# Merged prompt and paged attention of a hybrid decoder: eleven page slots instead of eight, one key page and one value page in turn in the load queue

## The diff under test

The layout of the tiles is changed so that there are 5 K slots (all in `mix`) and 6 V slots (five in `ring`, one in `mix`). Room for this comes from keeping one `z` and one `qz` (the laid-out queries) instead of two. The queue alternates single pages, K page n and V page n-18. V pages are weighed one per call. PE, DVE and ACT get another order within a step: on PE `turn(v)` and `sample_scores` come ahead of `turn_output`; on DVE page 0 is turned at the start of an even step, pages 1 and 2 after the pair's maxima, pages 3, 4, 5 at the start of the odd step and 6, 7 after its maxima; the reciprocals come after these turns; on ACT the exp over `z` comes ahead of the pair's exp. The pages that are loaded early wait for the store of the prompt's keys through a semaphore of its own, `k_out`.

```diff
-        zs = [part(F3, ZN), part(F3 + ZN, ZN)]
+        z = part(F3, ZN)
...
-        K_SLOTS, V_SLOTS, K_MIX = 4, 4, 3
-        assert F4 + K_MIX * D <= 17664 and (K_SLOTS - K_MIX + V_SLOTS) * D <= RING * KF2 * P
+        F4 = F3 + ZN
+        K_SLOTS, V_SLOTS, MIX_SLOTS, K_EARLY = 5, 6, 6, 3
+        assert F4 + MIX_SLOTS * D <= 17664 and (K_SLOTS + V_SLOTS - MIX_SLOTS) * D <= RING * KF2 * P
+        assert F4 + (K_SLOTS - K_EARLY) * D >= F3 + PT * D
         ring_flat = ring[:].rearrange("p r n -> p (r n)")
         def k_page(n):
-            r = n % K_SLOTS
-            return part(F4 + r * D, D) if r < K_MIX else ring_flat[:, 0:D]
+            return part(F4 + (n + K_SLOTS - K_EARLY) % K_SLOTS * D, D)
         def v_page(n):
-            r = n % V_SLOTS + 1
-            return ring_flat[:, r * D:(r + 1) * D]
+            r = n % V_SLOTS - 1
+            return ring_flat[:, r * D:(r + 1) * D] if r >= 0 else part(F4 + K_SLOTS * D, D)
...
-        V_BEHIND = NPAGES
+        V_BEHIND = NPAGES + 2
...
-                for n in range(K_MIX):
+                for n in range(K_EARLY):
...
-                for n in range(K_MIX, GR):
-                    load_page("k", n)
-                for n in range(GR, PAGES + V_BEHIND, GR):
-                    for g in range(GR):
-                        if n < PAGES:
-                            load_page("k", n + g)
-                    for g in range(GR):
-                        if n >= V_BEHIND:
-                            load_page("v", n + g - V_BEHIND)
+                sp.wait_ge(k_out, 16 * (PT + 1))
+                for n in range(K_EARLY, PAGES + V_BEHIND):
+                    if n < PAGES:
+                        load_page("k", n)
+                    if n >= V_BEHIND:
+                        load_page("v", n - V_BEHIND)
...
-                    query_blocks(0)
-                    query_blocks(1)
-                    for b in range(2, DB):
-                        pool.wait_ge(ksc_full, HALVES * (b - 1))
+                    for b in range(DB):
+                        if b:
+                            pool.wait_ge(ksc_full, HALVES * b)
...
                 for s in range(STEPS):
                     v, pair = s - LAG, s < PAIR_STEPS
-                    if 0 < s <= PAIR_STEPS:
-                        turn_output(s - 1)
                     if v >= 0:
                         turn(v)
                     if s % 2 == 0 and 2 <= s <= 2 * DB * HALVES:
                         sample_scores(s // 2 - 1)
+                    if 0 < s <= PAIR_STEPS:
+                        turn_output(s - 1)
                     if pair:
                         scores_of_pair(s)
                     if v >= 0:
                         weigh(v, 0)
+                        weigh(v, 1)
                     if pair:
-                        turn_pair(s)
+                        turn_item(2 * s)
                     if v > 0 and v % GR == 0:
                         output(v // GR - 1)
                     if v >= 0:
-                        weigh(v, 1)
+                        weigh(v, 2)
+                    if pair:
+                        turn_item(2 * s + 1)
+                    if v >= 0:
+                        weigh(v, 3)
                     if pair:
                         values_of_pair(s)
...
+                    if more:
+                        turn_pages(G, (3, 4, 5) if s % 2 else (0,))
                     if scored:
                         b, half = (G - 1) // HALVES, (G - 1) % HALVES
-                        z = zs[b % 2]
                         dve.wait_ge(ksc_out, G)
-                        step(dve.tensor_reduce(mx[:, b % 2, half:half + 1], z[:, half * KG * PAGE:(half + 1) * KG * PAGE],
-                                               AX.X, ALU.max))
+                        step(dve.tensor_reduce(mx[:, half:half + 1], z[:, half * KG * PAGE:(half + 1) * KG * PAGE], AX.X,
+                                               ALU.max))
                         if half == HALVES - 1:
-                            step(dve.tensor_reduce(mx[:, b % 2, HALVES:HALVES + 1], z[:, KEYS:ZN], AX.X, ALU.max))
+                            step(dve.tensor_reduce(mx[:, HALVES:HALVES + 1], z[:, KEYS:ZN], AX.X, ALU.max))
                             stepped()
-                            dve.tensor_reduce(nmx[:, b % 2:b % 2 + 1], mx[:, b % 2, :], AX.X, ALU.max, negate=True)\
-                               .then_inc(nmx_done, 1)
-                    elif more:
-                        turn_pages(G, (4, 5))
+                            dve.tensor_reduce(nmx[:, b % 2:b % 2 + 1], mx, AX.X, ALU.max, negate=True).then_inc(nmx_done, 1)
                     if pair:
                         for x in range(2):
                             n = item(2 * s + x)[2]
                             dve.wait_ge(sc_full, 2 * s + x + 1)
                             dve.tensor_reduce(nmax[:, x:x + 1], acc[:, 6 + x, 0:n], AX.X, ALU.max, negate=True)\
                                .then_inc(pmax_done, 1)
+                    if v > 0 and v % GR == 0:
+                        output(v // GR - 1)
+                    if more:
+                        turn_pages(G, (6, 7) if s % 2 else (1, 2))
+                    if pair:
                         for x in range(2):
                             dve.wait_ge(pexp_done, 2 * s + x + 1)
                             dve.reciprocal(rsum[:, x:x + 1], rsum[:, x:x + 1]).then_inc(rinv_done, 1)
-                    if more:
-                        turn_pages(G, (6, 7) if s % 2 else (0, 1, 2, 3))
                     if v >= 0 and v % GR == GR - 1:
                         b = v // GR
                         dve.wait_ge(zexp_done, b + 1)
...
                         dve.wait_ge(v_used, NPAGES * (b + 1))
                         dve.tensor_scalar(orow, acc[:, 5, 0:256], ssum[:, b % 2:b % 2 + 1], None, ALU.mult)\
                            .then_inc(orow_done, 1)
-                    if v > 0 and v % GR == 0:
-                        output(v // GR - 1)
...
-                act.wait_ge(nat_out, 16 * (PT + 1))
+                act.wait_ge(k_out, 16 * (PT + 1))
                 for s in range(STEPS):
                     v, pair = s - LAG, s < PAIR_STEPS
-                    if 0 < s <= PAIR_STEPS:
-                        q, h, n = item(2 * s - 2)
-                        act.wait_ge(ob_full, s)
-                        act.activation(big[:, h // 2, q * P:(q + 1) * P], acc[:, 6, 0:P], ACT.Copy).then_inc(ob_out, 1)
                     if v >= 0:
                         if v % GR == 0:
                             act.wait_ge(pn_full, v // GR + 1)
...
                     if scored:
                         G = s // 2 - 1
                         b, half = G // HALVES, G % HALVES
-                        z, NK = zs[b % 2], KG * 32
+                        NK = KG * 32
                         act.wait_ge(ksc_full, G + 1)
-                        if b >= 2 and half == 0:
-                            act.wait_ge(pt_full, GR * (b - 1))
+                        if b >= 1:
+                            act.wait_ge(pt_full, GR * (b - 1) + GR // HALVES * (half + 1))
                         if half == HALVES - 1:
                             act.activation(z[:, KEYS:ZN], acc[:, 1, NK:NK + NS], ACT.Copy)
                         act.activation(z[:, half * KG * PAGE:(half + 1) * KG * PAGE]
                                        .rearrange("p (g a s) -> p a g s", g=KG, a=GR),
                                        acc[:, 0:GR, 0:NK].rearrange("p a (g s) -> p a g s", g=KG), ACT.Copy)\
                            .then_inc(ksc_out, 1)
+                    if 0 < s <= PAIR_STEPS:
+                        q, h, n = item(2 * s - 2)
+                        act.wait_ge(ob_full, s)
+                        act.activation(big[:, h // 2, q * P:(q + 1) * P], acc[:, 6, 0:P], ACT.Copy).then_inc(ob_out, 1)
+                    if scored and half == HALVES - 1:
+                        act.wait_ge(nmx_done, b + 1)
+                        act.wait_ge(ksc_out, G + 1)
+                        act.activation(z, z, ACT.Exp, bias=nmx[:, b % 2:b % 2 + 1],
+                                       accum_out=ssum[:, b % 2:b % 2 + 1]).then_inc(zexp_done, 1)
                     if pair:
                         for x in range(2):
                             n = item(2 * s + x)[2]
...
                             n = item(2 * s + x)[2]
                             act.wait_ge(tr_full, 2 * s + x + 1)
                             act.activation(pT[:, x, 0:n], acc[:, 6 + x, 0:n], ACT.Copy).then_inc(tr_out, 1)
-                    if scored and half == HALVES - 1:
-                        act.wait_ge(nmx_done, b + 1)
-                        act.wait_ge(ksc_out, G + 1)
-                        act.activation(z, z, ACT.Exp, bias=nmx[:, b % 2:b % 2 + 1],
-                                       accum_out=ssum[:, b % 2:b % 2 + 1]).then_inc(zexp_done, 1)
-                    if pair:
                         for x in range(2):
```

(51 more changed lines are left out.)

12 lines of the change are left out of this document (5 added, 7 removed).

## What the kernel has to compute

```
# prompt, per block of 128 queries and per head (16 heads of 64)
logits = q @ k.T * scale + cum_q - cum_k ; causal mask ; p = softmax(logits) ; o = p @ v
# samples: b = 8 sequences, n = 4 new tokens
k_past = k_pool[page_table]      # 16 pages x (128 keys, 16 heads, 64)
v_past = v_pool[page_table]
logits = q @ [k_past, k_new].T * scale + suffix - suffix_new ; mask
p = softmax(logits) ; o = p @ [v_past, v_new]
return o @ wo, k, v, logf
```

## Where the time went without the edit

| | us |
|---|---|
| median of 3 runs | 3813.32 (3807.95 to 3815.68) |
| profiled execution, its own time | 3804.49 |
| its span | 3802.9 |
| the 37 steps of the merged loop, within the span | about 1097 to 1661 |
| mean granted clock of TensorE, whole span | 0.892 |

### Its profile

The page is one execution under the profiler, slowest core; times in us unless marked ns, Lnnn a source line. Parts: engine busy times, 40 slices in busy tenths (PEclk is TensorE's granted clock), DMA queues, the critical chain, the costliest instruction groups (busy, mean ns, idle before and its releaser), DMA issues.

```text
span 3802.9 us, 65339 instructions
## 1 busy us (share of the span) xinstructions
PE 3273.4 (86%) x27579; PEld 2975.6 (78%) x27579; DVE 1608.9 (42%) x2086; ACT 974.7 (26%) x1423; POOL 245.3 (6%) x331
## 2 busy tenths in 40 slices
PE   7998899998977788888999865279999799889997
PEld 6897799988854455567999754179999698779997
DVE  2324544323134343425442379854432432464423
ACT  3301322222112222323222235332222320232222
POOL 0000000003400000000000058200000000000000
PEclk9996899999977887878999987689999899789998
DMA  3113223323246666652333111023332120423231
GB/s 95 55 34 107 73 86 88 90 61 79 84 138 237 246 234 252 234 161 67 88 90 89 48 44 44 19 59 88 88 91 77 56 57 21 127 67 88 87 90 46
DMA packets 466049, 369.42 MB, mean 97 GB/s; under 512 B 16778, under 2 KB 429887, under 8 KB 465885
## 3 DMA queue, kind: packets, MB, share of 16 engines
q1 hardware_dynamic: 449808, 348.72, 29.4%
q10 hardware_dynamic: 11980, 17.28, 1.3%
q0 software_dynamic: 4096, 1.06, 0.3%
HBM read 348.68 MB, written 17.26 MB: 96 GB/s over the span
## 4 chain that ended last, share of the span: by engine, by line
PE 78%; DVE 10%; issue 5%; ACT 3%; DMA 3%; ACTq 0%; SPq 0%; DVEq 0%
PE acc L716 54%; PE acc L697 6%; PE acc L1050 3%; DVE big L1295 3%; DMA mix<-in_cache_fox_k 2%; PE acc L912 2%; PE acc L900 1%; PE acc L1095 1%; DVE rstd L1325 1%; DVE yT L1359 1%; DVE kT L1639 1%; DVE xT L1363 1%; PE acc L1002 1%; PE acc L1223 1%; PE acc L1011 1%
## 5 line engine op out<-in xcount | busy, mean ns | idle before, releaser
L716 PE MATMUL acc<-h_hi,wsp 128*128 128x272 f32 x5632 | 945.1, 290 | 66.2 <-DVE h_lo L1581 66.2
L1317 DVE TENSOR_TENSOR wsp<-ring,wsp 128x1024 fp32r<-128x1024 f32 (+1 forms) x320 | 417.0, 1306 | 1172.2 <-ACT wsp L1879 1172.2
L716 PEld LDWEIGHTS acc<-h_hi,wsp 128*128 128x128 f32 x5632 | 799.8, 190 | 68.8 <-issue 68.5
L1879 ACT ACTIVATE wsp<-ring 128x1024 fp32r<-128x1024 f32 (+1 forms) x320 | 358.6, 1124 | 1308.6 <-PE acc L716 1297.7
L716 PE MATMUL acc<-h_lo,wsp 128*128 128x272 f32 x3328 | 691.3, 289 | 0.0
L716 PEld LDWEIGHTS acc<-h_lo,wsp 128*128 128x128 f32 x3328 | 528.4, 190 | 0.0
L716 PE MATMUL acc<-g_hi,wsp 128*128 128x272 f32 x2816 | 474.0, 290 | 24.0 <-DVE g_lo L1576 24.0
L716 PEld LDWEIGHTS acc<-g_hi,wsp 128*128 128x128 f32 x2816 | 401.8, 191 | 24.9 <-issue 24.9
L716 PE MATMUL acc<-i_hi,wsp 128*128 128x272 f32 x1536 | 265.8, 295 | 37.0 <-DVE i_lo L1345 32.4
L716 PE MATMUL acc<-g_lo,wsp 128*128 128x272 f32 x1408 | 293.1, 290 | 0.0
L716 PEld LDWEIGHTS acc<-i_hi,wsp 128*128 128x128 f32 x1536 | 224.9, 195 | 39.8 <-issue 35.4
(11 more groups left out here) (287 smaller groups left out, 3196.4 us busy)
## 6 DMA issues: line engine op xcount, KB each, us to landing
ring<-in_ffn_w SPq DMA_DIRECT2D x176, 512.0 KB, 3.8
ring<-in_cache_fox_v SPq DMA_DIRECT2D x128, 512.0 KB, 4.8
mix<-in_cache_fox_k SPq DMA_DIRECT2D x96, 512.0 KB, 6.8
ring<-in_ffn_w SPq DMA_DIRECT2D x64, 704.0 KB, 4.7
ring<-in_cache_fox_k SPq DMA_DIRECT2D x32, 512.0 KB, 7.8
ring<-in_conv_w SPq DMA_DIRECT2D x24, 512.0 KB, 3.9
ring<-in_gla_wr SPq DMA_DIRECT2D x16, 512.0 KB, 4.1
ring<-in_gla_wv SPq DMA_DIRECT2D x16, 512.0 KB, 4.0
```

The lines of the kernel that those rows point to most:

```text
L716: last = pe.matmul(acc[:, bank + h, 0:HALF], wsp[:, s, w, k * P:(k + 1) * P], rhs[:, k0 + k, h * HALF:(h + 1) * HALF], start=start and k = ...
L1317: dve.tensor_tensor(wsp[:, s, 1, 0:tiles * P], ring[:, slot, 0:tiles * P], wsp[:, s, 0, 0:tiles * P], ALU.subtract).then_inc(wlo_done, 1)
L1879: act.activation(wsp[:, slot % SPLITS, 0, 0:tiles * P], ring[:, slot, 0:tiles * P], ACT.Copy)\
```

## On the chip

The kernel now needs 1.8% less time.

The changed kernel takes 3742.01 us (median of 4 runs, 3741.22 to 3744.53) against 3811.11 us before (4 runs). The ratio is 0.9819, 95% interval 0.9802 to 0.9836: 1.8% faster, some 69 us. The forecast was 3743 us.

A forecast was written before the change was run, and what follows sets the result against it. PE was taken as the bound, with 121 us of gaps and a mean clock of 0.76 in the merged loop. Terms -46 - 42 - 5 - 3 + 15 + 8 + 3 = -70 us gave 3734 profiled, median 3743 us; range 3700 to 3794.

The forecast's parts named there:

- (A): PE's wait ahead of the pair's transposes: K pages issued earlier no longer delay the odd step's maxima, -46 us.
- (E): `turn_output` moved behind the sample scores: its old wait is hidden, but PE meets ACT's copy, +15 us.
- timetable of page 5: K page 5, issued near T0+5 (T0: sample scores' end), lands at T0+11, turned by T0+12.3, before the maxima near T0+14.
- (B): PE's clock in the merged loop: less time at the lower level as long gaps go, -42 us.
- upper bound of 85 us: Clock gain in the merged loop if nothing were left at the lower level; half of it was taken.
- (C): Before a new sequence PE waits for DVE's L1678 behind two page turns instead of four, -5 us.
- (D): Last stretch of the loop: six V slots hold two more pages ready when the sample scores end, -3 us.
- (F): Instruction-fetch gaps inside the sample scores: more of them met while the clock is high, +8 us.
- (G): On ACT, the exp over `z` placed ahead of the pair's exp delays it slightly, eight times, +3 us.
- the gaps move to the fetch and the clock gains nothing: Rival: denser loads stall each sample score and the clock level falls each time; 3794 us, chance 0.16.
- the K wait moves behind the maxima: Slower rival: late page 7 in odd steps delays reciprocals, ACT's scaling and the sample scores; 3831 us, chance 0.09.
- It does nothing: Rival: DVE's turn order only shifts which page it waits for, slot gains equal the `turn_output` cost; 3813 us, chance 0.05.

The follow-up runs named there:

- 4 + 6: The changed kernel with 4 key slots and 6 value slots instead of 5 and 6: 3737.53 us, ratio 0.9806 to the kernel before.
- 5 + 4: The changed kernel with 5 key slots and 4 value slots instead of 5 and 6: 3798.36 us, ratio 0.9974 to the kernel before.
- small loads: Pages after each slot's first use load only 64 of 1024 columns: 3671.53 us in the changed kernel, 3686.33 us in the kernel before.

## Looking back

### Why the prediction was right, point by point

The time, 3743 us, was met within 1 us, and part of that is luck. The terms were to explain the profiled executions, where I forecast -70 us; those differ by 63.3 us (3804.49 and 3741.22), the loop by 63.8. The 8.8 us by which the median of before lay above its profiled execution, and which I carried over, made up for the rest: after the change the median is only 0.8 us above. And errors in the terms cancel.

- **(A) K waits, -46.** Right in mechanism, measured larger: PE's wait ahead of the transposes, without step 0, fell from 58.6 to 20.6 - 16.1 = 4.5 us, so -54. With the orders of before it fell to 13.1 us, -46; the 12.4 us of short waits that I left standing are there, and the moved `turn_output` took most of them away, which belongs with (E). What did it was named only in half. I gave both the new rule for key slots and the freed value slots as reasons; the 4 + 6 and 5 + 4 kernels show that the value slots did all of it, through the shared queue. The timetable of page 5 rests on that first freed value slot, and it held. In the step shown above T0 is 1544.0; page 5 is issued at T0+6.3 and turned, at T0+11.0 to 12.2, ahead of the maxima at T0+14.8:

```profile
1554.92 1.25 DVE L1638 STREAM_TRANSPOSE kT<-mix 128x1024 f32<-128x1024 f32 x1 [0.79 <-DMA mix<-in_cache_fox_k]
```

- **(B) Clock, -42.** The term that was mis-sized. PE's busy time fell by 25.9 us, at a mean clock of 0.81, just outside the 0.83 to 0.90 I named. I named the fetch gaps and the new gap of (E) as what would hold the clock down. The first is borne out in part: with small loads the gaps fall to 7.9 us and the clock rises to 0.88. But they don't explain the shortfall. With the orders of before and eleven slots there is more of them (34.4 + 8.7 = 43.1 us), and yet PE's busy time fell by 47 us, at a clock of 0.86. So my -42 fits the slots, and the new orders of work lost some 20 us of it. By what mechanism stays open. The upper bound of 85 us is not tested: with small loads PE was still busy for 384 and 379 us, up to 64 less than before, and at 0.88 and 0.89 part of the time was still at the lower level.
- **(C) L1678, -5.** PE's wait ahead of a new sequence for DVE's scaling, 5.3 us before, doesn't occur in the waits after. Right.
- **(D) End, -3.** 28.76 to 25.00 us: -3.8. Right, in mechanism too. From the end of the sample scores to the last scaling it is 29.9 to 30.0 us in the three kernels with four value slots, 26.1 in the changed one and 25.7 with 4 + 6.
- **(E) `turn_output`, +15.** 24.7 us ahead of L982 and 1.1 ahead of L1014, less 15.3 and 0.7: +9.8. Right in place, somewhat too dear, and not independent of (A): with `turn_output` at the head of the step PE waits 15.1 us ahead of the transposes, with it moved 4.5. Moving it between `turn(v)` and the sample scores brought some 17 us; in the profiled executions the loop is 15.6 us shorter, and 11.6 of them are busy time of PE.
- **(F) Fetch gaps, +8.** 26.0 to 37.0 us, +11. That they are fetches, and that the loads make them long, is shown above. The rule of the Trainium skill that I set beside it ("Runtime: NRT & Kernel Launch", Instruction fetch mechanics) calls the cost mostly hidden. By count the trace agrees, as 33 of 55 blocks cost PE no gap; but the other 22 cost it 37.6 us, nearly half of its idle time in the loop.
- **(G) exp over `z`, +3.** Not separated from the rest; no run here isolates it.

Idle terms: -54.1 - 5.3 + 9.8 + 11.0 = -38.6, against 38.0 less idle time of PE measured. The end lies in both sums.

The forecast for single double steps was worse than the sum. I gave 31 us for the last block of queries and 27 for the second; the rows show 34.38 and 29.08. The last four distances between groups of sample scores, 33.8 us on average after 36.2, say the same of the last block. Why it gained so little isn't settled by a run: its double step is 30.3 of 34.4 us busy, some of that at the lower level (0.82).

The rivals: "the gaps move to the fetch and the clock gains nothing" was in part true, since (B) and (F) went its way by a third. Of "the K wait moves behind the maxima" a little did happen: DVE waited 8.3 us for pages 6 and 7 ahead of the reciprocals, which I had named as a sign that the prediction is wrong, and ACT 21.8 us for the reciprocals; the sample scores covered it, as the run with earlier reciprocals shows. The other sign, sample scores that wait for the page turns (L1638 now), came once, for 1.0 us. "It does nothing" is nearly what either of the kernels with four value slots does.

### What to carry to other kernels

When loads of two kinds share one queue in order, count the slots of the kind that is freed late: the other kind waits behind it however many slots it has. Here two more value slots gave 1.6% (0.9974 to 0.9819) and one more key slot nothing. When a long piece of work of PE can cover a wait, put the producer ahead of it: transpose and copy before the sample scores, not after, was worth another 0.5%. But put something ahead of the producer too that covers its own wait: at the head of the step, ahead of `turn(v)`, the same move was worth nothing. A rearrangement that shows no gain may have moved a wait to the next engine; take the two waits together before giving it up.

### What the runs showed that was not expected

The undone orders were as fast as the new ones (3732.79 against 3742.01 us, intervals overlapping): the new orders of PE, DVE and ACT, the bulk of the edit, paid nothing with full loads, as PE waited less and ran at a lower clock. With small loads the changed kernel was 15 us ahead of the kernel before.

PE lost time to the page loads although it hardly waited for a page (3.3 us): it stood 37.0 us in the sample scores of the changed kernel for blocks of its own instructions that came late behind them, 7.9 us with small loads, and the clock was lower after such gaps (0.66 in the one shown). The bytes of the loads that were cut cost 3742 - 3672 = 70 us of a loop in which DMA was 68% busy.
